# A decoder layer on eight cores: the loads and copies of the prologue in another order

### What does this kernel compute?

```python
def rmsnorm(x, g):
    xf = x.astype(jnp.float32)
    y = xf * lax.rsqrt(jnp.mean(xf * xf, axis=-1, keepdims=True) + EPS)
    return (y * g.astype(jnp.float32)).astype(x.dtype)
...
    z = h @ w_in          # h = rmsnorm(x, g_pre_mix)
    (gq, gk, gv, gr, ga_low, rq, rk, rv, rg, gate_a, gate_b) = jnp.split(
        z, [int(s) for s in np.cumsum(IN_WIDTHS)[:-1]], axis=-1)
...
    log_alpha = jax.nn.log_sigmoid((ga_low @ w_gla_a2 + b_gla_a).astype(jnp.float32)) / GLA_TAU
...
    m = rmsnorm(mem, g_mem)
    k = (m @ w_xk).reshape(B, N_MEM, XA_HEADS, XA_DH)
```

### Which lines change?

The gain row of the first norm gets a semaphore of its own, and the load of it is issued right behind the first tile. The other constants are issued in five parcels between the loads of later tiles, and VectorE waits for all of them before tile 17. The three weight matrices are issued by GpSimd after the factors of tiles 3, 10 and 18, where they were issued ahead of everything. The copies of the turned tiles alternate: even tiles on VectorE as before, odd ones on ScalarE, with a new semaphore; `hT_done` picks the right one.

```diff
--- before.py
+++ after.py
@@ -324,7 +324,7 @@
 
 
     phase = Phases(sig)
-    ld_c = sig("ld_const"); ld_cb = sig("ld_constbf"); ld_x = [sig("ld_x%d" % i) for i in range(3)]
+    ld_c = sig("ld_const"); ld_gp = sig("ld_premixrow"); ld_cb = sig("ld_constbf"); ld_x = [sig("ld_x%d" % i) for i in range(3)]
     ld_w = [sig("ld_wslot%d" % i) for i in range(3)]; ld_gain = {a: sig("ld_gain" + a) for a in "GR"}
     ld_S = [sig("ld_state%d" % q) for q in range(4)]; st_S = [sig("st_state%d" % q) for q in range(4)]
     st_m = [sig("st_merged%d" % i) for i in range(3)]; st_kv = [sig("st_memkv%d" % i) for i in range(2)]
@@ -334,7 +334,7 @@
     a_sq = sig("a_sumsq"); a_gal = sig("a_gal"); a_z = sig("a_expz"); a_ln = sig("a_softplus")
     a_eb = sig("a_expcum"); a_gx = sig("a_expdecay"); a_T = sig("a_tanh"); a_v = sig("a_v")
     a_Sb = sig("a_statecast"); a_ss = sig("a_headsumsq"); a_fin = sig("a_finalstate")
-    a_mk = sig("a_memkv"); a_qkT = sig("a_retqkT")
+    a_mk = sig("a_memkv"); a_hT = sig("a_hT"); a_qkT = sig("a_retqkT")
     d_0 = sig("d_init"); d_xn = sig("d_xn"); d_hT = sig("d_hT"); d_sc = sig("d_scan"); d_q = sig("d_q")
     d_k = sig("d_k"); d_rot = sig("d_rotparts"); d_T = sig("d_qkT"); d_AT = sig("d_AT"); d_P = sig("d_state")
     d_u = sig("d_gateprod"); d_w = sig("d_gate"); d_bn = sig("d_bnstats"); d_mA = sig("d_glaout")
@@ -354,6 +354,9 @@
     d_2 = sig("d_post"); d_tr = sig("d_transposed"); d_xq = sig("d_xq"); d_mx = sig("d_max"); d_p = sig("d_probs"); d_pv = sig("d_xov")
     d_up = sig("d_up")
     g_2 = sig("g_rstd2"); g_x = sig("g_resid"); g_z = sig("g_maskq")
+
+    def hT_done(n):
+        return a_hT(n) if n % 2 else d_hT(n)
 
     def pl(c):
         return PLACE[c] % 3
@@ -480,8 +483,8 @@
 
         def free(bk):
             if last is None:
-                pe.wait_ge(*d_hT(18))
-                pe.wait_ge(*d_hT(17))
+                pe.wait_ge(*hT_done(18))
+                pe.wait_ge(*hT_done(17))
             elif bk < 6:
                 pe.wait_ge(*state_read(last, bk - 4))
             else:
@@ -599,14 +602,15 @@
         for n, t in enumerate(order):
             pe.wait_ge(*d_xn(t))
             if n >= 4:
-                pe.wait_ge(*d_hT(order[n - 4]))
+                pe.wait_ge(*hT_done(n - 4))
             pv = bank16(4 + n % 4)
             for k in range(8):
                 mm = pe.transpose(out=pv[:, k * 128:(k + 1) * 128], in_=m.xn[n % 2][:, k * 128:(k + 1) * 128], identity=identb[:])
             mm.then_inc(*p_nT.up(t))
             for j in range(5):
                 if t == min(4 * j + 3, 16):
-                    pe.wait_ge(*d_hT(t))
+                    for i in range(max(0, t - 3), t + 1):
+                        pe.wait_ge(*hT_done(i))
                     pe_chunk(pe, ("gal", j))
         pe.wait_ge(*ld_c("all"))
         for j in range(5):
@@ -642,6 +646,8 @@
             if n:
                 act.wait_ge(*a_sq("mix", n - 1))
             act.activation(out=m.junk2, in_=m.x[n % 3][:], func=AF.Square, accum_out=ss[:, n:n + 1]).then_inc(*a_sq.up("mix", n))
+            if n and (n - 1) % 2:
+                hT_copy(act, n - 1)
             for j in range(5):
                 if n == min(4 * j + 3, 16) and j:
                     gal(act, j - 1)
@@ -839,15 +845,17 @@
     def dve_mixer(dve):
         dve.memset(m.galT[:, 0:640], 1.0).then_inc(*d_0.up("galT"))
         dve.memset(m.Zq[:], 0.0).then_inc(*d_0.up("Zq"))
-        dve.wait_ge(*ld_c("all"))
+        dve.wait_ge(*ld_gp("all"))
         for n in range(19):
             t = n
+            if n == 17:
+                dve.wait_ge(*ld_c("all"))
             dve.wait_ge(*g_rs("mix", n))
             if n >= 2:
                 dve.wait_ge(*p_nT(n - 2))
             gain = m.gmem if t >= 17 else m.gpre[:]
             dve.scalar_tensor_tensor(out=m.xn[n % 2][:], in0=m.x[n % 3][:], scalar=rs[:, n:n + 1], in1=gain, op0=ALU.mult, op1=ALU.mult).then_inc(*d_xn.up(t))
-            if n:
+            if n and (n - 1) % 2 == 0:
                 hT_copy(dve, n - 1)
         hT_copy(dve, 18)
         scans(dve, 0)
@@ -856,10 +864,15 @@
             dve_period(dve, u, w)
         dve_period(dve, None, UNITS[-1])
 
-    def hT_copy(dve, n):
-        dve.wait_ge(*p_nT(n))
+    def hT_copy(eng, n):
+
+        eng.wait_ge(*p_nT(n))
         dst = m.hT[:, :, n * 128:(n + 1) * 128] if n < 17 else m.memT[:, :, (n - 17) * 128:(n - 16) * 128]
-        dve.tensor_copy(out=dst, in_=bank16(4 + n % 4).rearrange("p (k t) -> p k t", k=8)).then_inc(*d_hT.up(n))
+        src = bank16(4 + n % 4).rearrange("p (k t) -> p k t", k=8)
+        if n % 2:
+            eng.activation(out=dst, in_=src, func=AF.Copy).then_inc(*a_hT.up(n))
+        else:
+            eng.tensor_copy(out=dst, in_=src).then_inc(*d_hT.up(n))
 
     def scans(dve, h, ts=range(17)):
         dve.wait_ge(*a_ln(h))
@@ -1078,13 +1091,13 @@
     def pool_mixer(pool):
         pool.dma_start(out=identb[:], in_=cd["ident"].ap()).then_inc(*ld_cb.dma("all"))
         pool.dma_start(out=m.wga[:], in_=w_ga.ap().rearrange("(k p) n -> p k n", p=128)).then_inc(*ld_cb.dma("all"))
-        for n in range(3):
-            load_w(pool, n)
         pool.memset(half[:], -0.5).then_inc(*g_0.up("half"))
         pool.wait_ge(*g_0("half"))
         for n in range(19):
             pool.wait_ge(*a_sq("mix", n))
             rstd(pool, ss[:, n:n + 1], rs[:, n:n + 1], 1.0 / D, EPS, g_rs.up("mix", n), ("mix", n))
+            if n in (3, 10, 18):
+                load_w(pool, (3, 10, 18).index(n))
         midcum(pool, 0)
         for n, u in enumerate(UNITS):
             w = UNITS[n - 1] if n and is_core(UNITS[n - 1]) else None
@@ -1207,34 +1220,41 @@
             src = xin(n) if n < 17 else memp.ap()[(n - 17) * 128:(n - 16) * 128, :]
             sp.dma_start(out=m.x[n % 3][:], in_=src).then_inc(*ld_x[n % 3].dma(n))
 
-        for n in range(3):
-            load_x(n)
         def c(dst, src):
             sp.dma_start(out=dst, in_=src).then_inc(*ld_c.dma("all"))
-        c(m.gpre[:], row(gvec["g_pre_mix"], 0, D))
-        c(m.gmem, row(gvec["g_mem"], 0, D))
-        for j in range(4):
-            c(m.galT[32 * j:32 * j + 16, 640:1152], w_a2.ap())
-            c(m.galT[32 * j + 16:32 * j + 17, 640:1152], b_a.ap())
-        for k in "ps":
-            c(m.caus[k][:], cd["caus_" + k].ap())
-            c(m.first[k][:], cd["first_" + k].ap())
-            c(m.vsc[k][:], cd["vsc_" + k].ap())
-            c(m.epsr[k][:], cd["eps_" + k].ap())
-        c(m.ind4[:], cd["ind4"].ap())
-        for n in gcol:
-            c(gcol[n][:], gvec[n].ap())
-        c(m.cos[:], cd["cos"].ap())
-        c(m.sin[:], cd["sin"].ap())
 
         def load_gain(a, h):
             sp.dma_start(out=m.gain[a][:], in_=row(g_h[a], h * 256, 256)).then_inc(*ld_gain[a].dma(h))
 
-        for a in "GR":
-            load_gain(a, 0)
+        load_x(0)
+        sp.dma_start(out=m.gpre[:], in_=row(gvec["g_pre_mix"], 0, D)).then_inc(*ld_gp.dma("all"))
+        load_x(1)
+        load_x(2)
         for n in range(3, 19):
             sp.wait_ge(*d_xn(n - 3))
             load_x(n)
+            if n == 4:
+                for j in range(4):
+                    c(m.galT[32 * j:32 * j + 16, 640:1152], w_a2.ap())
+                    c(m.galT[32 * j + 16:32 * j + 17, 640:1152], b_a.ap())
+            if n == 6:
+                c(m.gmem, row(gvec["g_mem"], 0, D))
+                for k in "ps":
+                    c(m.first[k][:], cd["first_" + k].ap())
+            if n == 8:
+                for k in "ps":
+                    c(m.caus[k][:], cd["caus_" + k].ap())
+                    c(m.vsc[k][:], cd["vsc_" + k].ap())
+                    c(m.epsr[k][:], cd["eps_" + k].ap())
+            if n == 10:
+                c(m.ind4[:], cd["ind4"].ap())
+                for g in gcol:
+                    c(gcol[g][:], gvec[g].ap())
+                for a in "GR":
+                    load_gain(a, 0)
+            if n == 12:
+                c(m.cos[:], cd["cos"].ap())
+                c(m.sin[:], cd["sin"].ap())
         def state(u, src):
             return src.ap()[:, u[0], :, :].rearrange("b d v -> d b v")
 
```

### What does the profiler show before the change?

The page is one execution under the profiler, slowest core; times in us unless marked ns, Lnnn a source line. Parts: engine busy times, 40 slices in busy tenths (PEclk is TensorE's granted clock), DMA queues, the critical chain, the costliest instruction groups (busy, mean ns, idle before and its releaser), DMA issues.

```text
span 1856.0 us, 28804 instructions; the slowest of 8 cores (1838.7 to 1856.0 us)
## 1 busy us (share of the span) xinstructions
PE 1477.1 (80%) x8940; PEld 805.5 (43%) x8940; DVE 817.9 (44%) x1614; ACT 613.5 (33%) x1211; POOL 480.7 (26%) x685
## 2 busy tenths in 40 slices
PE   0368897789778878988477777776449999999997
PEld 0235454445445445555244435433214444555453
DVE  0446656765676666665235353634113031223140
ACT  1334344333444343333145444433313031213130
POOL 1122223332432233223233434350510101101101
PEclk9869899999999999999688889987769999999999
DMA  9720224222332333356750724485599101111100
GB/s 187 189 83 19 86 93 83 49 86 93 61 60 92 99 60 55 103 115 123 190 120 12 149 90 81 136 132 119 91 212 168 64 27 44 65 40 46 63 24 34
DMA packets 105771, 169.13 MB, mean 91 GB/s; under 512 B 7636, under 2 KB 59860, under 8 KB 105624
## 3 DMA queue, kind: packets, MB, share of 16 engines
q0 software_dynamic: 36496, 61.94, 21.6%
q1 hardware_dynamic: 69128, 105.36, 17.7%
HBM read 182.54 MB, written 46.66 MB: 123 GB/s over the span
## 4 chain that ended last, share of the span: by engine, by line
PE 56%; DVE 11%; issue 10%; DMA 9%; ACT 6%; POOL 4%; POOLq 1%; SPq 1%; DVEq 1%; ACTq 0%
PE ps L451 15%; PE ps L2019 13%; PE ps L2031 13%; PE ps L1384 4%; DMA xscr<-t 2%; PE ps L1414 2%; PE ps L456 2%; ACT t L713 1%; DVE t L868 1%; DVE t L980 1%; DMA t<-xp 1%; DMA t<-c_sin 1%; PE ps L1369 1%; DMA t<-mscr 1%; PE ps L582 1%
## 5 line engine op out<-in xcount | busy, mean ns | idle before, releaser
L451 PE MATMUL ps<-t 128*128 128x256 bf16 (+1 forms) x2720 | 459.3, 322 | 14.7 <-DVE t L920 6.4
L451 PEld LDWEIGHTS ps<-t 128*128 128x128 bf16 x2720 | 263.7, 100 | 175.2 <-issue 52.4
L2019 PE MATMUL ps<-t 128*128 128x384 bf16 (+1 forms) x1280 | 238.7, 350 | 26.3 <-DMA t<-hscr 26.3
L2031 PE MATMUL ps<-t 128*128 128x512 bf16 x1088 | 235.6, 379 | 0.0
L1108 POOL TENSOR_SCALAR t<-t 128x1 f32<-128x1 f32 (+1 forms) x140 | 29.8, 213 | 707.7 <-ACT t L2052 399.8
L2019 PEld LDWEIGHTS ps<-t 128*128 128x128 bf16 x1280 | 125.8, 98 | 138.6 <-issue 29.8
L2065 DVE SCALAR_TENSOR_TENSOR t<-ps,t 128x384 bf16<-128x384 f32 (+1 forms) x160 | 97.5, 611 | 152.2 <-ACT t L2047 152.2
L2031 PEld LDWEIGHTS ps<-t 128*128 128x128 bf16 x1088 | 106.5, 98 | 128.0
L1162 POOL TENSOR_TENSOR t<-t 128x512 f32<-128x512 f32 x64 | 82.3, 1287 | 305.7 <-DVE t L922 305.4
L780 ACT ACTIVATE t<-ps 128x512 f32<-128x512 f32 x136 | 80.5, 592 | 204.6 <-PE ps L451 201.4
L2047 ACT ACTIVATE t<-ps 128x384 bf16<-128x384 f32 (+1 forms) x160 | 85.3, 533 | 180.9 <-PE ps L2019 113.4
(11 more groups left out here) (160 smaller groups left out, 1914.5 us busy)
## 6 DMA issues: line engine op xcount, KB each, us to landing
t<-xp SPq DMA_DIRECT2D x32, 512.0 KB, 5.8
t<-w_inh POOLq DMA_DIRECT2D x8, 2048.0 KB, 18.4
xscr<-t SPq DMA_DIRECT2D x17, 512.0 KB, 5.3
t<-xscr SPq DMA_DIRECT2D x17, 512.0 KB, 3.7
t<-sgla SPq DMA_DIRECT2D x16, 512.0 KB, 7.5
oglas<-t SPq DMA_DIRECT2D x16, 512.0 KB, 3.0
t<-sret SPq DMA_DIRECT2D x16, 512.0 KB, 7.6
orets<-t SPq DMA_DIRECT2D x16, 512.0 KB, 3.1
```

The lines of the kernel that those rows point to most:

```text
L451: mm = pe.matmul(out=bank(b)[:, off:off + w], lhsT=m.hT[:, k, c0 + i * 128:c0 + (i + 1) * 128], rhs=sl[:, k, w0:w0 + w], start=(k == 0), s ...
L2019: mm = pe.matmul(out=bank(r % 4)[:, 0:nt].rearrange("p (i t) -> p i t", i=T), lhsT=w[:, k, (f % 4) * 128:(f % 4) * 128 + 128], rhs=t3.hT[: ...
L2031: mm = pe.matmul(out=PSD[2 + n % 2][:, hf * 512:(hf + 1) * 512], lhsT=t3.uT[:, f, i * 128:(i + 1) * 128], rhs=w_dn_piece(f // 4)[:, f % 4, ...
```

### How fast was the old version?

| what | value |
|---|---|
| time, median of 3 runs | 1857.67 us (1856.9 to 1863.59) |
| the profiled execution's own time | 1857.58 us |
| its span (slowest core) | 1856.0 us |
| spans of the 8 cores | 1838.7 to 1856.0 us |
| busy: TensorE / VectorE / ScalarE / GpSimd | 80% / 44% / 33% / 26% |
| TensorE's granted clock, cores' means | 0.918 to 0.922 of full speed |
| TensorE busy, 0 to 40 us / 40 to 70 us | 0.00 / 8.47 us |
| TensorE busy, 70 to 130 us | 33.41 us |

### Did it help?

The edit saved 1.0% of the run time.

The changed kernel takes 1840.03 us (median of 6 runs) against 1860.87 us (median of 6 runs of the kernel before, beside it): a ratio of 0.9895, 95% interval 0.9879 to 0.9911, so about 20 us faster. The forecast was 1825 us, 33 us faster.

A forecast was written before the change was run, and what follows sets the result against it. The prologue bounds: with the first wait gone, buffer loop (66 us) and DMA engines (74 us) put the last normalisation at 75 us, 33 us earlier. Nearly all reaches the end: 1857.7 - 33 = 1825 us, range 1812 to 1840.

The forecast's parts named there:

- the first tile would no longer wait for the last constant: Prologue, tile 0: it needs only its own load, factor and gain row, so it is normalised at about 11 us, not 44.
- the last normalisation would move from 108.5 to 75 us: End of the prologue's tiles: the last tile's normalisation starts 33 us earlier, at 75 us instead of 108.52.
- nearly all of these 33 us would reach the end: Behind the prologue: gate, scans and first projection keep their length, the mixer is bound by TensorE; 1857.7 - 33 = 1825 us.
- two paces: Prologue after the first tile: the loop of three buffers (66 us) and the DMA engines (74 us) pace the tiles.
- the loop of three buffers: Prologue tiles: 3.05 us a step, from tile 4 to tile 16 of the old profile; 18 such steps end at 66 us.
- 45 + 29 = 74 us of work for the DMA engines: Prologue loads: 45 us of hardware queue plus 29 us for the two matrices ahead of the last tile.
- The wait that the prediction put first: Prologue chain: wait from 19.77 us on the sine table, last constant issued; tile 0 normalised only at 44 us.
- The copies: Prologue: moving half of them to ScalarE relieves VectorE, but neither is full at 3 us a tile; given no gain.
- The strongest way to end slower: First units: late weights collide with the first states, stall the units and eat more than the gain; 1865 us, slower 0.03.

### Why the prediction fell short

The kernel took 1840.03 us, 0.03 us past the forecast range of 1812 to 1840 us, and gained 20 us of the 33 foretold. The prediction said that the first tile would no longer wait for the last constant, that the last normalisation would move from 108.5 to 75 us, and that nearly all of these 33 us would reach the end. The first and the third came true: the first tile is normalised at 9.7 us on the slowest core (11 was forecast), and 16.7 us gained at the last tile became 17.6 us at the end. The second did not: the last normalisation came at 91.8 us.

**The step that failed** is "I put the last normalisation at 75 us". It had two paces, 66 us for the loop of three buffers (a tile is loaded when the one three places back is normalised) and 45 + 29 = 74 us of work for the DMA engines, and let the larger set the time, as if the engines were busy without a gap up to the last tile. The DMA work was sized right: 44.6 + 31.1 = 75.7 us measured. But it took 92 us to pass, because the engines were idle for 16 us of them: 6 us ahead of the first matrix (a share of 0.72 over 22 us), 4 us between the two matrices (0.64 over 12 us) and 6 us behind the last load (0.01 from 86 to 92 us). While a matrix flows, tiles creep (11 us between tiles 6 and 7); when it is through, the three buffers do not ask for enough to fill the engines. The 6 us at the end are a term that neither pace held: the data of tile 17 are there, but ScalarE first waits 4.0 us for a gate projection of TensorE. The kernel before showed this term, with tile 16 normalised at 99.68 us and tile 17 at 108.52, 8.8 us later and not 3.05.

So the two paces do not run beside each other, they add in large part. With all three matrices issued behind the last tile, the loop alone took 72.3 us (66 were reckoned), its engines 62% busy; with two matrices among the tiles the last one came at 92.1 us, and with all three in front, the rest of the change in place, at 102.8 us. Each matrix, about 15 us of DMA work, cost about 10 us on top of the loop, and only a third of it went into the loop's gaps. Dividing the DMA work by the busy share of the kernel before (41.2% + 39.7% = 81% of 109 us) would have given 74 / 0.81 = 91 us, but that it fits is partly chance: for the kernel with all matrices last the same sum gives 45 / 0.81 = 56 us, and 72.3 were measured.

**The main cause of the measured gain** is the later place of the weight matrices: one of three, 15.5 us of all DMA engines, no longer passes ahead of the last tile, and the other two start behind tiles 3 and 10. Moving the matrices alone, in the kernel before, brought the last normalisation from 110.0 to 94.6 us (medians of the cores), 15.4 of the 17.9 us that the whole change brought; the time was 1842.3 us against 1840.0 for the whole. With the rest of the change already in, the same move brought 10.7 us (102.8 to 92.1). No run keeps all three among the tiles, so what the mere later start is worth, beside the one matrix less, is not shown apart.

**The wait that the prediction put first** was worth almost nothing by itself. The chain of waits showed 24.23 us on the sine table, the last of the constants. With the gain row's own semaphore alone the first tile came 36 us earlier and the last 0.4 us earlier, 109.5 against 110.0. Three tiles went through, the buffers were full, and the next tiles waited for loads in the same full DMA queues, the longest wait in the chain 32.43 us. On top of the later matrices the rest of the change (semaphore, constants, copies together) brought 2.5 us.

**The copies** were given nothing, and with all of them on VectorE again the last tile came at 93.0 against 92.1 us: right. The constants in one row early gave 92.6 us: their place made no difference either, once the matrices were late.

**The strongest way to end slower**, late weights that stall the first units, did not happen: the first two matrices land 28.0 and 30.1 us after their issue, 46.7 and 86 us, ahead of the first projection at 101.6 us. Only with all three issued behind tile 18 did the first one become a wait, and that kernel was still 19.4 us faster than the changed one.

The Trainium skill, "DMA: Bandwidth & Descriptors", section "Queues, rings and completion order", says that each DMA engine takes turns between the queues that have work, a packet at a time. The traces fit this, but do not show the single turns: from 24 to 46 us, beside the first matrix, the software queue held 62.2% of the engines' time and the hardware queue 40.3%, and a tile's load took 21.3 us (median) where it had taken 4.4 us in the first 20 us.

### What carries over to other kernels?

The longest wait in a chain is not yet a gain: look at what the next link waits for, and whether it would meet the same full engine. Here a wait of 24 us was removed for 0.4 us at the stage's end, while putting the bulk loads later, one of three behind the stage, brought 15.4 us in the kernel before, and putting the other two behind it as well (about 29 us of DMA work) brought 19.8 us in the changed one. When a loop of few buffers shares DMA engines with bulk loads, do not take the larger of the two times: here each matrix added two thirds of its DMA work to the loop's own time. Add what stands between the last load and the end of the stage, and put the bulk behind the loop, if what needs it starts late enough.

### What did the runs show of the hardware?

A matrix that is cast from f32 to bf16 on its way costs more than the bytes that it writes: 2.10 MB written held all 16 engines for 15.5 us (55.3% of 20 to 48 us), 135 GB/s, while the hardware queue passed 12.81 MB in 44.6 us, 287 GB/s. By the f32 bytes that it reads, twice as many, it is 271 GB/s, close to the other queue; no run loads the matrix without a cast.

The mean granted clock fell, 0.918 on the slowest core before and 0.909 after, while the kernel became faster. The fall lies in the first 140 us, 0.84 before and 0.74 after; behind them both kernels have 0.92. The changed kernel's windows, 20 to 50 us:

```profile
20.00:30.00 10.00, 6.20 (x32) 3.20 (x32) 4.06 (x5) 2.06 (x3) 1.55 (x4) 1.00 0.96 164
30.00:40.00 10.00, 1.01 (x8) 0.78 (x8) 1.28 (x1) 2.06 (x3) 0.74 (x2) 0.54 0.96 181
40.00:50.00 10.00, 1.01 (x8) 0.77 (x8) 2.02 (x3) 2.78 (x5) 1.48 (x4) 0.50 0.79 200
```

The clock is recorded at its upper level (1.00, 2.4 GHz) to 30 us and at or near its lower one (0.50, 1.2 GHz) in the next 20 us, in which TensorE did 1.01 us of work in each ten after 6.20 us in the ten before. In the kernel before the first 70 us are recorded at 1.00, 45 of them ahead of TensorE's first matmul, and these idle microseconds count in its mean.
